# Suffix sums of the log decays: one fp32 matmul per tile, or two fp32r matmuls on parts made by GpSimd

## The chip, the cores and the metric

The kernel runs on all 8 cores of one Trainium2 chip, each core on its own share of the rows, with no exchange between them. The metric is the device time in microseconds of the slowest core.

## The reference, cut to what matters

One block of a hybrid encoder: 2048 frames of width 1024 and 16 meta tokens, a combined projection, sliding-window attention beside gated linear attention (GLA), an output projection and a gated feed-forward network. The change lies in the GLA part. Per token and key column there is a log decay, and each key is weighted by the exponential of the sum of the log decays behind it:

```
log_a = log_sigmoid(z_g @ w_gla_gate + b_gla_gate) / 16
G = cumsum(log_a)                      # along the tokens of a chunk
k_dec = k * exp(G_tot - G)             # G_tot - G: the suffix sum
dS = einsum('thk,thv->hkv', k_dec, v)  # what a chunk adds to the state
S = exp(G_tot) * S + dS
```

## The kernel before

Each core owns 256 rows (2 tiles of 128) and computes by itself the GLA state that all tokens ahead of its rows leave behind. These are the prefix: 14 full tiles of 128 rows and an edge tile of 30 (PRE = 15), walked from the newest to the oldest. Row 0 of each full tile holds no token: it carries the sum of the log decays of all tiles walked before, so that one matmul with a triangular matrix of ones over 16 (`later`) gives the suffix sums over tile and carry together.

Nearly all large matmuls are split by hand: an operand is written as a high part of type fp32r and a low part (the remainder, also fp32r), and three fp32r matmuls (high by high, low by high, high by low) stand for one fp32 matmul. ScalarE (ACT) rounds the high part, VectorE (DVE) subtracts to make the low part. The suffix sum is an exception: both its operands are fp32.

The engines' programs are written out by hand, one in-order list per engine, joined by semaphores. In the stage of the prefix, step j works on tile n = j + 2 (tiles 0 and 1 are the core's own), and in it:

- TensorE (PE) computes keys and gate inputs of tile n (`kz`, L1306 to L1308, 24 matmuls, with the transpose of z of tile n-1, L1418, in the middle), the gate of tile n-1 (L1424), the suffix sum of tile n-2 (`suffix`, L1446), and the outer products of tile n-3 (`outer`, L1462 to L1464, 12 matmuls of 512 columns).
- ACT copies out the keys (L561), takes Abs, Exp and Ln of the gate (L569 to L573) and Exp of the suffix sum (`decays`, L580), rounds the tile's rows (`prep_tok`, L554) and features (`prep_hi`, L522), and squares and takes the root for the norm.
- DVE splits z (L921, L924), writes the log decays `la` over `u` (`log_gate`, L939) and the carry into their row 0 (L950), makes the decayed keys and their two parts (`decayed_k`, L962, L967, L969), copies the turned z (L931), and makes the low parts of features (`prep_lo`, L901) and rows (`tok_lo`, L911), then the norm's Newton step (L887 to L891). In a few steps other work lies between: L1021 and L1032 (scales of the attention part and of the gates), L876 (the low part of a weight unit).

GpSimd (POOL) does one thing in the whole kernel, at its start: it copies the norm gains (L445). SyncE (SP) issues all loads.

Of the kernel before, what the change touches and what calls it, by code (L numbers as in the profile page):

```python
# [16 lines left out]
F32 = mybir.dt.float32  # L17
F32R = mybir.dt.float32r
BF16 = mybir.dt.bfloat16
ALU = mybir.AluOpType  # L20
# [3 lines left out]
P = 128  # L24
# [5 lines left out]
TILES = OWN // P  # L30
# [7 lines left out]
KEYW = GLA_HEADS * DK  # L38
# [11 lines left out]
OLD = slice(EDGE_OLD, P)  # L50
TAU = 16.0

NT = TILES + PRE
# [65 lines left out]
def build(nc, dram):  # L119
    with ExitStack() as sems:  # L120
        def sem(name):
            return sems.enter_context(nc.semaphore(name))

        program(nc, sem, dram)


def program(nc, sem, dram):
# [11 lines left out]
    later_chunk, fold, later, later_old = (cst[:, HEAD_CST + i * P:HEAD_CST + (i + 1) * P] for i in range(4))  # L139
# [11 lines left out]
    sums = [stat[:, 56 + 8 * t:64 + 8 * t] for t in range(TILES)]  # L151
# [19 lines left out]
    def sbuf1(name, shape, dt=F32):  # L171
        return first.enter_context(nc.sbuf_tensor(name, shape, dt))
# [35 lines left out]
    k_n = [sbuf1(f"k_n{i}", [P, KZW]) for i in range(3)]  # L208
    u = [sbuf1(f"u{i}", [P, KEYW]) for i in range(2)]
    la = u  # L210
    gate_raw = u[0][0:Z_STACK, :]

    with ExitStack() as early:
# [33 lines left out]
    ZB, SUF = B[2], B[3]  # L247
# [9 lines left out]
    gain_ok, rope_in, turn_in, cst_in = sem("gain_ok"), sem("rope_in"), sem("turn_in"), sem("cst_in")  # L257
# [4 lines left out]
    x_hi_ok, x_lo_ok, x_sq, t_hi_ok, t_lo_ok = (sem(n) for n in ("x_hi_ok", "x_lo_ok", "x_sq", "t_hi_ok", "t_lo_ok"))  # L262
    eps_ok, x_ln, x_y_ok, x_newton = sem("eps_ok"), sem("x_ln"), sem("x_y_ok"), sem("x_newton")
    a1_mm, q_mm, v_mm, r_mm, kz_mm = (sem(n) for n in ("a1_mm", "q_mm", "v_mm", "r_mm", "kz_mm"))
    a1_ev, q_ev, v_ev, r_ev, kz_ev = (sem(n) for n in ("a1_ev", "q_ev", "v_ev", "r_ev", "kz_ev"))
    z_hi_ok, z_lo_ok, zt_mm, zt_ok = sem("z_hi_ok"), sem("z_lo_ok"), sem("zt_mm"), sem("zt_ok")
    gate_mm, abs_ok, exp_ok, ln_ok = sem("gate_mm"), sem("abs_ok"), sem("exp_ok"), sem("ln_ok")
    la_ok = sem("la_ok")
    suf_mm, dec_ok, carry_ok, kd_ok, kd_hi_ok = (
        sem(n) for n in ("suf_mm", "dec_ok", "carry_ok", "kd_ok", "kd_hi_ok"))  # L270
    outer_mm = sem("outer_mm")
# [24 lines left out]
    CONSTS = 2  # L296
# [17 lines left out]
    def x_count(pi):  # L314

        return TILES + pi + 1
# [125 lines left out]
    def gpsimd(pool):  # L442

        pool.wait_ge(raw_in[0], 16)
        pool.tensor_copy(gains[:, :], raw[0][:, 512:512 + 3 * KT]).then_inc(gain_ok, 1)  # L445

    def unit_target(n):
        name = UNITS[n][0]
        if name[0] == "KZ":
            k = 2 * name[1]  # L450
            return (kz_hi[:, k:k + 2, :].rearrange("p k c -> p (k c)"), kz_lo[:, k:k + 2, :].rearrange("p k c -> p (k c)"))
        slot = RING_INDEX[name] % RING
        return wh[slot][:, :], wl[slot][:, :]
# [850 lines left out]
    def tensor(pe):  # L1304
# [121 lines left out]
        def suffix(n):  # L1426

            i = n % 2
            if n < TILES:
                if n == 0:  # L1430
                    pe.wait_ge(kz_ev, TILES)
                else:
                    pe.wait_ge(dec_ok, n)
                pe.wait_ge(la_ok, n + 1)
                pe.wait_ge(cst_in, 16 * CONSTS)
                pe.matmul(SUF[:, 0:KEYW], later_chunk, la[i][:, :], start=True, stop=True)
                for g in range(2):
                    e = pe.matmul(SUF[:, KEYW + 2 * g:KEYW + 2 * g + 2], la[i][:, g * P:g * P + P], in_chunk, start=True,
                                  stop=True)
                e.then_inc(suf_mm, 1)  # L1440
                return
            pe.wait_ge(dec_ok, n)
            pe.wait_ge(la_ok, n + 1)
            pe.wait_ge(carry_ok, n - TILES + 1)
            rows, sums = (OLD, later_old) if n == NT - 1 else (slice(0, P), later)
            pe.matmul(SUF[:, 0:KEYW], sums[rows, :], la[i][rows, :], start=True, stop=True).then_inc(suf_mm, 1)  # L1446

        def outer(j, g):

# [60 lines left out]
        for i in range(2 * TILES):  # L1510
            turn_p(i)
            own("R", i, B[0:2], r_mm, (0,))
            if i + 1 < 2 * TILES:
                scores(i + 1)
            if i % 2 == 0:
                turn_z(i // 2)
            own("R", i, B[0:2], r_mm, (1,))
            attend(i)
            if i % 2 == 0:
                gate(i // 2)  # L1520
            elif i == 1:
                suffix(0)


        suffix(TILES - 1)
        for j in range(PRE):
            n = j + TILES
            kz(n, n - 1 if j else None)
            if j >= 1:
                gate(n - 1)  # L1530
            if j >= 2:
                suffix(n - 2)
            if j == 2:

                pe.wait_ge(att_sq, TILES)
                pe.wait_ge(cst_in, 16 * CONSTS)
                pe.matmul(FOLD, fold, a_ss, start=True, stop=True).then_inc(fold_mm, 1)
            if j >= 3:
                outer(j - 3, 0)
                outer(j - 3, 1)  # L1540
# [51 lines left out]
        for half in range(2):  # L1592
            pe.wait_ge(at_lo_ok, 3 + half)
            rows = slice(half * CHUNK, half * CHUNK + CHUNK)
# [158 lines left out]
    with everything, nc.Block() as block:  # L1753
        @block.sync
        def _(sp):
            sync(sp)

        @block.gpsimd
        def _(pool):
            gpsimd(pool)  # L1760

        @block.scalar
        def _(act):
            scalar(act)

        @block.vector
        def _(dve):
            vector(dve)

        @block.tensor  # L1770
        def _(pe):
            tensor(pe)
# [110 lines left out]
```

## Time and profile before

| what | value |
|---|---|
| median of 3 runs | 425.47 us (424.96 to 426.36) |
| the profiled execution's own time | 426.02 us |
| its slowest core, first to last instruction | 424.2 us |
| PE, DVE, ACT, POOL busy on it | 401.2, 279.8, 264.2, 0.6 us |
| spans of the 8 cores | 419.2 to 424.2 us |

All stages of the kernel lie one behind the other on PE: projections of the core's own rows with attention (to about 89 us), the prefix (to about 190 us), the output projection with the linear attention, and the feed-forward network (from about 240 us). Times in the rows further down are microseconds from the first instruction of the core named.

### The profile page before, as it was taken

What the parts mean: (1) busy time and instruction counts of PE and PEld (TensorE: products, weight loads), DVE (VectorE), ACT (ScalarE), POOL (GpSimd) and SP (SyncE); (2) the same over time, 40 slices, a digit from 0 to 9 for tenths busy, and PEclk for the clock granted to TensorE, in tenths of its full rate; (3) what the DMA queues carried; (4) which work ended last, traced back from release to release, by engine and by line L of the source; (5) the groups of instructions that cost most, each with busy time, mean ns of one, the idle gap of its engine ahead of it and who ended that gap; (6) DMA issues with size and microseconds to landing.
All of it is one profiled execution on the core that took longest, in us unless ns stands there. A gap on an engine that the chain in (4) does not pass through costs nothing.

```text
span 424.2 us, 6015 instructions; the slowest of 8 cores (419.2 to 424.2 us)
## 1 busy us (share of the span) xinstructions
PE 401.2 (95%) x2131; PEld 333.6 (79%) x2131; DVE 279.8 (66%) x564; ACT 264.2 (62%) x524; POOL 0.6 (0%) x5
## 2 busy tenths in 40 slices
PE   3799999998999999999899999999999999999993
PEld 2587787787988989878678888888888899888882
DVE  3568966479798999977658675755756564644324
ACT  4488459789888898556364956456464734633313
POOL 0000000000000000000000000000000000000000
PEclk9999999999999999998999999999999999999999
DMA  7998194068556644126615475656363566476002
GB/s 204 266 284 263 53 258 188 2 198 281 168 164 212 216 156 147 52 73 206 218 51 195 138 267 193 200 173 221 115 215 124 182 260 198 198 249 198 2 0 100
DMA packets 21454, 73.04 MB, mean 172 GB/s; under 512 B 2384, under 2 KB 2864, under 8 KB 21424
## 3 DMA queue, kind: packets, MB, share of 16 engines
q1 hardware_dynamic: 21424, 72.66, 52.3%
q8 instruction: 17, 0.28, 0.3%
q14 instruction: 13, 0.11, 0.1%
HBM read 71.60 MB, written 1.05 MB: 171 GB/s over the span
## 4 chain that ended last, share of the span: by engine, by line
PE 71%; DVE 10%; DMA 8%; ACT 6%; issue 3%; SPq 1%; DVEq 0%; ACTq 0%
PE bank L1671 10%; PE bank L1670 10%; PE bank L1669 10%; DMA raw<-w_in 7%; PE bank L1728 5%; PE bank L1726 5%; PE bank L1727 5%; PE bank L1462 3%; PE bank L1464 3%; PE bank L1463 3%; DVE wl L876 2%; PE bank L1308 2%; PE bank L1306 2%; PE bank L1307 2%; ACT wh L504 2%
## 5 line engine op out<-in xcount | busy, mean ns | idle before, releaser
L876 DVE SCALAR_TENSOR_TENSOR wl<-raw,gains,wh 128x512 fp32r<-128x512 f32 (+2 forms) x143 | 98.3, 746 | 36.3 <-ACT wh L504 36.3
L504 ACT ACTIVATE wh<-raw,gains 128x512 fp32r<-128x512 f32 (+2 forms) x143 | 91.9, 714 | 21.8 <-DMA raw<-w_in 10.0
L1669 PE MATMUL bank<-wh,ht_hi 128*128 128x512 f32 (+1 forms) x192 | 72.7, 379 | 0.0
L1671 PE MATMUL bank<-wl,ht_hi 128*128 128x512 f32 (+1 forms) x192 | 72.3, 376 | 0.0
L1670 PE MATMUL bank<-wh,ht_lo 128*128 128x512 f32 (+1 forms) x192 | 72.2, 376 | 0.0
L1671 PEld LDWEIGHTS bank<-wl,ht_hi 128*128 128x128 f32 x192 | 36.2, 189 | 7.0
L1669 PEld LDWEIGHTS bank<-wh,ht_hi 128*128 128x128 f32 x192 | 36.2, 189 | 6.9
L1670 PEld LDWEIGHTS bank<-wh,ht_lo 128*128 128x128 f32 x192 | 36.2, 189 | 6.9
L874 DVE TENSOR_TENSOR wl<-raw,wh 128x1024 fp32r<-128x1024 f32 x22 | 26.6, 1222 | 21.7 <-ACT wh L502 21.4
L1335 PE MATMUL bank<-wh,x_hi 128*128 128x512 f32 (+1 forms) x72 | 29.3, 407 | 10.1 <-DVE wl L876 10.1
L502 ACT ACTIVATE wh<-raw 128x1024 fp32r<-128x1024 f32 x22 | 22.8, 1058 | 22.2 <-PE bank L1728 17.2
L1306 PE MATMUL bank<-kz_hi,p_hi 128*128 128x272 f32 x120 | 35.9, 299 | 0.0
L1726 PE MATMUL bank<-wh,a_hi 128*128 128x512 f32 x88 | 34.8, 396 | 0.0
L1728 PE MATMUL bank<-wl,a_hi 128*128 128x512 f32 x88 | 34.8, 395 | 0.0
L1727 PE MATMUL bank<-wh,a_lo 128*128 128x512 f32 x88 | 34.8, 395 | 0.0
L1308 PE MATMUL bank<-kz_hi,p_lo 128*128 128x272 f32 x120 | 34.7, 289 | 0.0
L1307 PE MATMUL bank<-kz_lo,p_hi 128*128 128x272 f32 x120 | 34.6, 289 | 0.0
L1338 PE MATMUL bank<-wl,x_hi 128*128 128x512 f32 (+1 forms) x72 | 28.0, 389 | 0.0
L1337 PE MATMUL bank<-wh,x_lo 128*128 128x512 f32 (+1 forms) x72 | 27.9, 388 | 0.0
L1462 PE MATMUL bank<-x_hi,kd_hi 128*128 128x512 f32 (+1 forms) x60 | 26.0, 433 | 1.0 <-DVE stat L1012 1.0
L1335 PEld LDWEIGHTS bank<-wh,x_hi 128*128 128x128 f32 x72 | 13.9, 193 | 14.8 <-DVE wl L876 12.4
L820 ACT ACTIVATE a_hi<-bank 128x512 fp32r<-128x512 f32 (+1 forms) x12 | 6.1, 560 | 28.5 <-PE bank L1682 28.5
(213 smaller groups left out, 752.8 us busy)
## 6 DMA issues: line engine op xcount, KB each, us to landing
raw<-w_gu SPq DMA_DIRECT2D x44, 512.0 KB, 4.6
raw<-w_down SPq DMA_DIRECT2D x22, 512.0 KB, 4.5
raw<-w_in SPq DMA_DIRECT2D x19, 512.0 KB, 7.6
raw_f<-pre_feat SPq DMA_DIRECT2D x16, 512.0 KB, 4.6
raw_t<-pre_tok SPq DMA_DIRECT2D x16, 512.0 KB, 4.8
raw<-w_out SPq DMA_DIRECT2D x8, 512.0 KB, 4.4
raw<-w_kz SPq DMA_DIRECT2D x4, 272.0 KB, 2.7
raw_f<-own_feat SPq DMA_DIRECT2D x4, 256.0 KB, 5.7
```

Source lines behind the costliest of these rows:

```text
L504: e = act.activation(hi[:, o:o + w], raw[n % RAW_SLOTS][:, o:o + w], ACT.Copy, scale=g)
L876: e = dve.scalar_tensor_tensor(out=lo[:, c], in0=raw[n % RAW_SLOTS][:, c], scalar=g, in1=hi[:, c].bitcast(F32), op0=ALU.mult, op1=ALU.subt ...
L1306: pe.matmul(out, hi, w_hi, start=start, stop=False)
L1307: pe.matmul(out, hi, w_lo, start=False, stop=False)
L1308: return pe.matmul(out, lo, w_hi, start=False, stop=stop)
L1335: pe.matmul(bank[:, 0:width], hi, w_hi, start=k == 0, stop=False)
L1669: pe.matmul(bank[:, 0:w], hi, w_hi, start=k == 0, stop=False)
L1670: pe.matmul(bank[:, 0:w], lo, w_hi, start=False, stop=False)
L1671: e = pe.matmul(bank[:, 0:w], hi, w_lo, start=False, stop=k == KT - 1)
L1726: pe.matmul(out, hi, w_hi, start=k == 0, stop=False)
L1727: pe.matmul(out, lo, w_hi, start=False, stop=False)
L1728: return pe.matmul(out, hi, w_lo, start=False, stop=k == HT - 1)
```

## The change

For the 14 full prefix tiles, POOL now waits until `la` and its carry row are written, copies `la` to `la_hi` (fp32 to fp32r), and then subtracts, `la_lo` = `la` - `la_hi`. Both are double-buffered. PE waits for `la_lo` as well, and runs two fp32r matmuls, on `la_hi` and on `la_lo`, with an fp32r copy of `later` that POOL makes once. The suffix sums of tiles 0 and 1 and of the edge tile stay single fp32 matmuls.

```diff
--- before.py
+++ after.py
@@ -208,6 +208,9 @@
     k_n = [sbuf1(f"k_n{i}", [P, KZW]) for i in range(3)]
     u = [sbuf1(f"u{i}", [P, KEYW]) for i in range(2)]
     la = u
+    la_hi = [sbuf1(f"la_hi{i}", [P, KEYW], F32R) for i in range(2)]
+    la_lo = [sbuf1(f"la_lo{i}", [P, KEYW], F32R) for i in range(2)]
+    later_r = sbuf1("later_r", [P, P], F32R)
     gate_raw = u[0][0:Z_STACK, :]
 
     with ExitStack() as early:
@@ -265,7 +268,7 @@
     a1_ev, q_ev, v_ev, r_ev, kz_ev = (sem(n) for n in ("a1_ev", "q_ev", "v_ev", "r_ev", "kz_ev"))
     z_hi_ok, z_lo_ok, zt_mm, zt_ok = sem("z_hi_ok"), sem("z_lo_ok"), sem("zt_mm"), sem("zt_ok")
     gate_mm, abs_ok, exp_ok, ln_ok = sem("gate_mm"), sem("abs_ok"), sem("exp_ok"), sem("ln_ok")
-    la_ok = sem("la_ok")
+    la_ok, la_hi_ok, la_lo_ok, later_r_ok = sem("la_ok"), sem("la_hi_ok"), sem("la_lo_ok"), sem("later_r_ok")
     suf_mm, dec_ok, carry_ok, kd_ok, kd_hi_ok = (
         sem(n) for n in ("suf_mm", "dec_ok", "carry_ok", "kd_ok", "kd_hi_ok"))
     outer_mm = sem("outer_mm")
@@ -443,6 +446,21 @@
 
         pool.wait_ge(raw_in[0], 16)
         pool.tensor_copy(gains[:, :], raw[0][:, 512:512 + 3 * KT]).then_inc(gain_ok, 1)
+        pool.wait_ge(cst_in, 16 * CONSTS)
+        pool.wait_ge(x_lo_ok, x_count(TILES))
+        pool.wait_ge(v_mm, TILES - 1)
+        pool.tensor_copy(later_r[:, :], later).then_inc(later_r_ok, 1)
+
+
+        for n in range(TILES, NT - 1):
+            i, j = n % 2, n - TILES
+            pool.wait_ge(la_ok, n + 1)
+            pool.wait_ge(carry_ok, j + 1)
+            if j >= 2:
+                pool.wait_ge(suf_mm, n - 1)
+            pool.tensor_copy(la_hi[i][:, :], la[i][:, :]).then_inc(la_hi_ok, 1)
+            pool.wait_ge(la_hi_ok, j + 1)
+            pool.tensor_tensor(la_lo[i][:, :], la[i][:, :], la_hi[i][:, :].bitcast(F32), ALU.subtract).then_inc(la_lo_ok, 1)
 
     def unit_target(n):
         name = UNITS[n][0]
@@ -1442,8 +1460,13 @@
             pe.wait_ge(dec_ok, n)
             pe.wait_ge(la_ok, n + 1)
             pe.wait_ge(carry_ok, n - TILES + 1)
-            rows, sums = (OLD, later_old) if n == NT - 1 else (slice(0, P), later)
-            pe.matmul(SUF[:, 0:KEYW], sums[rows, :], la[i][rows, :], start=True, stop=True).then_inc(suf_mm, 1)
+            if n == NT - 1:
+                pe.matmul(SUF[:, 0:KEYW], later_old[OLD, :], la[i][OLD, :], start=True, stop=True).then_inc(suf_mm, 1)
+                return
+            pe.wait_ge(later_r_ok, 1)
+            pe.wait_ge(la_lo_ok, n - TILES + 1)
+            pe.matmul(SUF[:, 0:KEYW], later_r[:, :], la_hi[i][:, :], start=True, stop=False)
+            pe.matmul(SUF[:, 0:KEYW], later_r[:, :], la_lo[i][:, :], start=False, stop=True).then_inc(suf_mm, 1)
 
         def outer(j, g):
```

PE at the end of an ordinary step of the prefix. `kz_hi`, `kz_lo` are the split weights of keys and gate inputs, `p_hi`, `p_lo` the split features; `cst` holds `later`; `x_hi`, `x_lo` here are the split rows. Before:

```order
L1306 MATMUL bank<-kz_hi,p_hi 128x272
L1307 MATMUL bank<-kz_lo,p_hi 128x272
L1308 MATMUL bank<-kz_hi,p_lo 128x272
L1424 MATMUL bank<-gate_w,z_t 128x256 [waits zt_ok]
L1446 MATMUL bank<-u,cst 128x256 [waits carry_ok,la_ok,dec_ok]
L1462 MATMUL bank<-x_hi,kd_hi 128x512 [waits t_lo_ok,kd_ok]
L1463 MATMUL bank<-x_lo,kd_hi 128x512
L1464 MATMUL bank<-x_hi,kd_lo 128x512
L1462 MATMUL bank<-x_hi,kd_hi 128x512
```

With the change:

```order
L1324 MATMUL bank<-kz_hi,p_hi 128x272
L1325 MATMUL bank<-kz_lo,p_hi 128x272
L1326 MATMUL bank<-kz_hi,p_lo 128x272
L1442 MATMUL bank<-gate_w,z_t 128x256 [waits zt_ok]
L1468 MATMUL bank<-la_hi,later_r 128x256 [waits later_r_ok,carry_ok,la_lo_ok,la_ok,dec_ok]
L1469 MATMUL bank<-la_lo,later_r 128x256
L1485 MATMUL bank<-x_hi,kd_hi 128x512 [waits t_lo_ok,kd_ok]
L1486 MATMUL bank<-x_lo,kd_hi 128x512
L1487 MATMUL bank<-x_hi,kd_lo 128x512
L1485 MATMUL bank<-x_hi,kd_hi 128x512
```

One fp32 matmul has become two fp32r ones with the same place in the order; the first has two waits more, `later_r_ok` and `la_lo_ok`. What stands before and after it is as it was.

POOL, from its copy of the gains on; before, that copy was its last instruction:

```order
L448 COPY gains<-raw 128x24 [waits raw_in0]
L452 CAST later_r<-cst 128x128 [waits v_mm,x_lo_ok,cst_in]
L461 CAST la_hi<-u 128x256 [waits carry_ok,la_ok]
L463 ISA
L463 TENSOR_TENSOR la_lo<-u,la_hi 128x256 [waits la_hi_ok]
L461 CAST la_hi<-u 128x256 [waits carry_ok,la_ok]
L463 TENSOR_TENSOR la_lo<-u,la_hi 128x256 [waits la_hi_ok]
L461 CAST la_hi<-u 128x256 [waits suf_mm,carry_ok,la_ok]
L463 TENSOR_TENSOR la_lo<-u,la_hi 128x256 [waits la_hi_ok]
```

The pair of copy and subtraction comes 14 times. From the third on the copy also waits for the suffix sum two tiles back, which frees the buffer. The orders of DVE and ACT are unchanged.

## Rows read from the trace of the kernel before

**Rows 1.** The page of the slowest core: its span, then busy time by engine
```profile
span 424.2 us, 6015 instructions; the slowest of 8 cores (419.2 to 424.2 us)
PE 401.2 (95%) x2131; PEld 333.6 (79%) x2131; DVE 279.8 (66%) x564; ACT 264.2 (62%) x524; POOL 0.6 (0%) x5
```
**Rows 2.** Windows: length, then PE, PEld, DVE, ACT, POOL busy, clock, DMA
```profile
150.00:160.00 10.00, 10.00 (x65) 9.19 (x64) 8.94 (x24) 8.99 (x18) 0.00 (x0) 1.00 0.58 192
```
**Rows 3.** Timeline of PE, start of `kz` and end of a step: start, length
```profile
151.31 0.29 PE L1306 MATMUL bank<-kz_hi,p_hi 128*128 128x272 f32 x1
...
154.44 0.29 PE L1424 MATMUL bank<-gate_w,z_t 96*128 96x256 f32 x1
154.56 0.60 PE L1446 MATMUL bank<-u,cst 128*128 128x256 f32 x2
154.81 0.58 PE L1462 MATMUL bank<-x_hi,kd_hi 128*128 128x512 f32 x1
155.23 0.39 PE L1463 MATMUL bank<-x_lo,kd_hi 128*128 128x512 f32 x1
```
**Rows 4.** The chain of waits, 90 to 200 us: first and last L1446, one gate
```profile
108.42 0.43 PE bank L1446 x2
...
121.25 0.29 DVE z_t L931
121.59 0.39 PE bank L1424
...
178.41 0.43 PE bank L1446 x2
```
**Rows 5.** Timeline of VectorE in one step, from the carry on
```profile
151.54 0.41 DVE L950 TENSOR_SCALAR u<-bank 1x256 f32<-1x256 f32 x1
151.88 0.46 DVE L962 SCALAR_TENSOR_TENSOR k_n<-k_n,stat,u 128x256 f32<-128x256 f32 x1
152.38 0.35 DVE L967 TENSOR_SCALAR kd_hi<-k_n,stat 128x256 fp32r<-128x256 f32 x1
...
153.17 0.28 DVE L931 CAST z_t<-bank 96x128 fp32r<-96x128 f32 x1
```
**Rows 6.** Waits from 85 to 230 us: total, times, longest
```profile
DVE p_lo L901 <- ACT p_hi L522: 3.0, 5, 0.6
```
**Rows 7.** VectorE groups by form, 110 to 176 us: busy, mean ns, idle before
```profile
L969 DVE SCALAR_TENSOR_TENSOR kd_lo<-k_n,stat,kd_hi 128x256 fp32r<-128x256 f32 x10 | 4.8, 485 | 0.4
L876 DVE SCALAR_TENSOR_TENSOR wl<-raw,gains,wh 128x1024 fp32r<-128x1024 f32 x2 | 2.6, 1278 | 0.0
```
**Rows 8.** Timelines of VectorE and GpSimd at the start, core 7
```profile
4.48 0.69 DVE L896 TENSOR_TENSOR x_lo<-raw_f,x_hi 128x512 fp32r<-128x512 f32 x1 [3.18 <-ACT x_hi L515]
5.19 0.20 POOL L445 COPY gains<-raw 128x24 f32<-128x24 f32 x1 [4.74 <-DMA raw<-first_unit]
```
**Rows 9.** The same on core 6
```profile
4.75 0.69 DVE L896 TENSOR_TENSOR x_lo<-raw_f,x_hi 128x512 fp32r<-128x512 f32 x1 [3.45 <-ACT x_hi L515]
4.82 0.68 POOL L445 COPY gains<-raw 128x24 f32<-128x24 f32 x1 [4.37 <-DMA raw<-first_unit]
```
**Rows 10.** Timeline, core 5: first carry row, its suffix sum, the one two later
```profile
94.18 0.27 DVE L947 MEMSET u<- 1x256 f32 x1
...
95.97 0.60 PE L1446 MATMUL bank<-u,cst 128*128 128x256 f32 x2
...
108.26 0.60 PE L1446 MATMUL bank<-u,cst 128*128 128x256 f32 x2
```
**Rows 11.** Loads: a table load of ScalarE; DMA issues, KB each, us to landing
```profile
0.74 1.28 ACT L488 ACT_TABLE_LOAD   x1 [0.74 <-PEq L1876]
...
raw_f<-own_feat SPq DMA_DIRECT2D x4, 256.0 KB, 5.7
```
**Rows 12.** Timeline around a suffix sum in a step where VectorE is late
```profile
145.92 0.41 DVE L950 TENSOR_SCALAR u<-bank 1x256 f32<-1x256 f32 x1
...
148.12 0.60 PE L1446 MATMUL bank<-u,cst 128*128 128x256 f32 x2
```

## The prediction

> **What bounds the kernel.** I read the page, then the windows, the timeline of PE, the chain of waits, the timeline of DVE, and last the little there is of GpSimd. On the slowest core PE is busy for 401.2 of 424.2 us [rows 1]. In the stage of the prefix it is busy without a gap, at a granted clock of 1.00, and DVE for 8.94 of 10 us [rows 2]. So a microsecond taken off PE here is worth a microsecond only if DVE keeps up, and DVE has about one tenth in hand.
>
> The chain of waits says where it does not keep up. In the steps with extra work on DVE, the gate matmul L1424 waits for the turned z (L931) and the chain comes to PE through DVE, as at 121.25 us [rows 4]. Five of the nine steps between 114 and 174 us have such extra work (L1021, L1032, three times L876). What DVE has left is its wait for `p_hi`: 3.0 us in five waits of 0.6 [rows 6], one of which opens the stretch, so 2.4 us inside it.
>
> **What is taken off PE.** The fp32 suffix sum shows as 0.43 us on the chain [rows 4]. In the timeline it starts at 154.56; the matmul behind it, L1462, is followed by L1463 at 155.23, and 512 columns take 0.23 a piece, so it holds PE for 155.23 - 154.56 - 0.23 = 0.44 us [rows 3]. The new matmuls have the form of the gate matmul, fp32r with 256 columns, which holds PE for 0.12 us (154.44 to 154.56) [rows 3]. Two are 0.24: a saving of 0.20 us per tile. Ten full tiles' sums lie on the chain, from 108.42 to 178.41 [rows 4]; 2.0 us is therefore the most that this part can bring, not 14 x 0.2. In a step that is paced through DVE the saving is not seen at all.
>
> **What GpSimd takes.** Alone, its copy of 24 columns takes 0.20 us, on core 7, where it begins once DVE's subtraction has ended [rows 8]. Columns cost: DVE's two-input operation grows from 485 to 1278 ns between 256 and 1024 columns, 1.03 ns each [rows 7]. At that rate 256 columns are 0.27 us on top of some 0.15 of start, for copy and subtraction each. That is the low bound; for the high one I let the subtraction, with its two inputs, take twice the time per column, 0.54. The Trainium skill (GPSIMD Engine Reference, section 3.1) gives about 2.6 cycles per element for a two-input operation on GpSimd, so 0.56 us here as an estimate.
>
> The pair has to be done between the carry and the suffix sum. The carry row ends at 146.33 and the sum starts at 148.12 where DVE is late [rows 12], so 1.79 us; elsewhere 154.56 - 151.95 = 2.61 [rows 3, 5]. Alone the pair fits, with 0.4 + 0.4 to 0.7 us.
>
> **What it takes from DVE.** On core 6 the same 24-column copy takes 0.68 us. It begins at 4.82, while DVE runs a subtraction of two SBUF operands (4.75 to 5.44), and ends at 5.50, 0.06 behind it [rows 9]. The copy was held until DVE was through. The trace has no DVE operation that starts behind a running copy, so the reverse has to be bounded: none, or the whole of GpSimd's data time. The Trainium skill (SBUF — State Buffer, "two separate sides") says that the two share a port pair that either one locks for its whole instruction. By that rule the reverse hold is full; without it the sum would be that of the third rival.
>
> I take a hold in both directions. Right behind the carry DVE runs L962, L967, L969 [rows 5], all reading SBUF, two of them with two tensors. GpSimd's copy waits for L962, then holds L967 for 0.27; the subtraction waits for L967, then holds L969 for 0.27 to 0.54. So each step costs DVE D = 0.54 to 0.81 us; I take 0.7. The pair ends at about 152.34 + 0.3 + 0.35 + 0.5 = 153.5, within 1.6 us of the carry, and the suffix sum itself hardly waits. What comes late is the turned z (L931), so PE waits ahead of L1424.
>
> With D = 0.7, DVE has 9 x 0.7 = 6.3 us more to do in the stretch and 2.4 us to take it from: **+3.9 us**. PE's saving in these nine steps is hidden behind that. Below D = 0.27 (2.4 / 9) nothing would be lost.
>
> **The first pair.** GpSimd's order has one more instruction, an "ISA" at L463, once, ahead of the first subtraction. I take it for a load of the code that the subtraction needs. The trace has no such load; its bounds are the table load of ScalarE, 1.28 us, and a transfer from HBM, 5.7 us for 256 KB at the start [rows 11]. Code must come from HBM, so I take 5.7. The Trainium skill (GPSIMD Engine Reference, section 2.1) gives about 6 us for the first call after a load; by it the sum below is 0.3 higher.
>
> GpSimd reaches it once the first carry row is cleared at 94.45 [rows 10]. So `la_lo` of the first tile is there at 94.45 + 0.4 + 5.7 + 0.5 = 101.0 instead of the sum's start at 95.97. Of these 5.1 us some is absorbed: from this sum to that of two tiles later the kernel before takes 12.29 us (95.97 to 108.26) [rows 10], where PE itself has only two of `kz` with the gate (151.31 to 154.44 is 3.13, and 0.12, each [rows 3]), two short sums and one `outer` (12 x 0.23), together 9.7. Held up only by PE, it arrives at 110.7, 2.5 us later than before: **+2.5 us**. Keys, rows and gates of the next tiles run on meanwhile, and a hold of DVE here falls into that wait.
>
> **The end.** Two sums on the chain behind the stretch, at 174 and 178.41, save 0.2 each: **-0.4 us**. `later_r` is one small copy before the stage starts: nothing, hidden by all else. The two more waits of PE's matmul are on semaphores set long before or counted above. Behind the prefix all else moves with PE.
>
> **The sum.** 3.9 + 2.5 - 0.4 = +6.0 us on the profiled execution's 426.02 us (424.2 from first to last instruction, 1.8 around it). That execution is 0.55 above the median of the runs, 425.47, so the forecast is 425.47 + 6.0 = 431.5 us. From the bounds (D 0.54 to 0.81, load 1.3 to 5.7, of which up to 2.6 us are absorbed wholly) it runs from 427.9 to 432.5, and to 434.5 if the load takes 2 us longer under the DMA traffic.
>
> **Rivals.** A measurement of this kernel can tell about 0.3%, 1.3 us, from no change: 424.2 to 426.7.
>
> 1. GpSimd gives way and never gets between DVE's operations. Then DVE loses nothing, but where it runs without a gap (L962, L967, L969, then L901 and L911 of 1.2 us) the subtraction ends a further 1.2 us later, some 2.9 us behind the carry, against 1.6 to 1.8 at hand. In the five late steps PE waits 1.2 us ahead of the sum: +6.0, with the load (+2.5) and 0.5 of savings +8.0, so 433.5; if it is held by both of them in some steps, up to 436.5. For it speaks that the one pair seen is of this kind [rows 9]; against it, that DVE's next operation waits for a semaphore, in which a queued copy gets in. Chance 0.17.
>
> 2. Hold as forecast, but no load to speak of, because the ISA row is a small thing like the one at the program's start. Then one D of 0.7 falls on the chain at 101 us, less three savings of 0.2: 3.9 + 0.7 - 0.6 = +4.0, so 429.5. Chance 0.10.
>
> 3. The load, but no hold of DVE (D below 0.27). The nine steps give -0.9 (a saving in each step that PE paces, none where the gate waits for L931), the end -0.4, the load +2.5: +1.2, so 426.7, on the edge of what can be told. Chance 0.15.
>
> 4. Neither: GpSimd's pair fits into the 1.79 us, and DVE is not touched. It decides when D is below 0.27 and the pair ends within 1.6 us. Then PE's shorter sums show: -0.9 in the nine steps, -0.4 at the end, -0.2 ahead of them, 1.5 of the possible 2.0 us: 424.0, faster. For it speaks that PE is without a gap [rows 2]; against it, the held copy [rows 9] and the ISA row. Chance 0.08.
>
> **Chances and range.** The forecast has 0.50. Slower by over 0.3% are the forecast, rivals 1 and 2 and half of 3, together 0.84, of which I give 0.02 to holds too small to show: 0.82. Within 0.3% are those, the other half of 3 and a quarter of 4: 0.12. Faster is the rest of 4: 0.06. The range leaves rival 4 out below and the worst of rival 1 above: 425.5 to 436.5.
>
> **What would show it.** Right: POOL copies and subtractions of 0.4 us and more whose ends follow DVE's by 0.06; L967 and L969 starting later behind L962, or recorded longer, by 0.5 to 0.8 together; L1424 waiting for L931 in most steps, and the time from the sum at about 120 to that at about 180 longer by some 4 us; one gap of 5 us on PE ahead of the first L1468, the stage 2.5 us late by the third sum. Wrong: DVE's three operations as close as before; no gap at the first sum; PE waiting at L1468 for `la_lo` in later steps (rival 1); or two new matmuls that hold PE for more than 0.3 us together, which would take the saving away but leave the rest.

## The result and the profile after

The changed kernel takes 429.67 us (median of 8 runs, 429.02 to 431.16) against 425.95 for the kernel before in the same sessions: a ratio of 1.0091, 95% interval 1.0071 to 1.0111. Two executions more, of 451.6 and 469.2 us, in which one die was granted a lower clock throughout, are left out. It is slower, by 3.7 to 3.9 us where 6.0 were forecast. The profiled execution takes 430.18 us, its slowest core 428.4 from first to last instruction. The page, span and busy time by engine:

```profile
span 428.4 us, 6075 instructions; the slowest of 8 cores (421.9 to 428.4 us)
PE 402.9 (94%) x2131; PEld 335.4 (78%) x2131; DVE 285.6 (67%) x564; ACT 264.9 (62%) x524; POOL 23.1 (5%) x34
```

DVE runs the same 564 instructions as before, and is busy for 5.8 us more [rows 1]. Most of that is the hold, recorded as longer operations: twelve `kd_lo` at 0.92 instead of 0.48 us are 5.3 us of it. The number of PE's records stays at 2131, since the fp32 matmul was recorded as two.

Each time a suffix sum starts is a post by which the stage can be cut. PE's timeline, the first matmul of the sums of the first, third, fourth, thirteenth and fourteenth full tile:

```profile
98.51 0.36 PE L1468 MATMUL bank<-la_hi,later_r 128*128 128x256 f32 x1 [2.18 <-POOL la_lo L463]
...
110.81 0.28 PE L1468 MATMUL bank<-la_hi,later_r 128*128 128x256 f32 x1
...
117.10 0.28 PE L1468 MATMUL bank<-la_hi,later_r 128*128 128x256 f32 x1
...
178.19 0.34 PE L1468 MATMUL bank<-la_hi,later_r 128*128 128x256 f32 x1
...
182.51 0.36 PE L1468 MATMUL bank<-la_hi,later_r 128*128 128x256 f32 x1
```

Before, the third sum came at 108.26 [rows 10] and the thirteenth at 174.07, 65.81 us apart, and the third was 12.41 us behind the gate matmul of the second step (95.85 to 108.26). In the table below and in the experiments, "start" is this first stretch, "ten steps" the second.

| stretch | before | after | difference |
|---|---|---|---|
| start: gate of the second step to the third sum | 12.41 | 96.04 to 110.81, 14.77 | +2.36 |
| ten steps: third to thirteenth sum | 65.81 | 67.38 | +1.57 |
| end: thirteenth sum to the edge tile's gate | 6.01 | 178.19 to 184.22, 6.03 | +0.02 |

Together +3.95 us on this core; the medians differ by 3.7, the spans by 4.2. The ten steps are alike on all eight cores (65.79 to 65.83 us before, 67.27 to 67.47 after), the start is not, as shown below. Each difference has its rows. At the start, the timelines of DVE and of GpSimd:

```profile
94.95 1.21 DVE L919 TENSOR_TENSOR p_lo<-raw_f,p_hi 128x1024 fp32r<-128x1024 f32 x1
96.08 1.21 DVE L929 TENSOR_TENSOR x_lo<-raw_t,x_hi 128x1024 fp32r<-128x1024 f32 x1
97.21 0.35 DVE L905 SCALAR_TENSOR_TENSOR stat<-stat 128x1 f32<-128x1 f32 x1
...
97.79 0.59 DVE L909 SCALAR_TENSOR_TENSOR stat<-stat 128x1 f32<-128x1 f32 x1
```

```profile
94.78 2.78 POOL L461 CAST la_hi<-u 128x256 fp32r<-128x256 f32 x1 [42.05 <-DVE u L965]
97.64 0.73 POOL L463 TENSOR_TENSOR la_lo<-u,la_hi 128x256 fp32r<-128x256 f32 x1
100.05 0.40 POOL L461 CAST la_hi<-u 128x256 fp32r<-128x256 f32 x1 [1.69 <-DVE u L968]
```

The same copy takes 0.40 us where DVE stands idle (100.05) and 2.78 us where DVE runs `p_lo` and `x_lo`. It ends at 97.56, 0.27 behind the end of `x_lo` at 97.29. An estimate of what its 256 columns take is 0.22 us, from the GpSimd copies of 128 and 256 columns (0.29 and 0.40 us). So its data moved only behind `x_lo`: between `p_lo` and `x_lo`, which follow each other without idle time, it did not get in. In turn DVE's tiny L905 and L909, 0.15 us otherwise, are held behind GpSimd. PE waits 2.18 us for the first `la_lo`.

The wait does not reach the third sum whole, and it has a second cost. The windows from 90 to 110 us, in the form of [rows 2] (the granted clock is third from the right): core 5 before, then core 0 and core 5 of the changed kernel, and of core 5 the stretch from 99.6 us:

```profile
90.00:110.00 20.00, 17.64 (x118) 15.95 (x118) 18.00 (x44) 18.36 (x41) 0.00 (x0) 1.00 0.80 255
90.00:110.00 20.00, 15.78 (x107) 14.41 (x107) 17.76 (x42) 17.09 (x39) 5.92 (x6) 1.00 0.75 247
90.00:110.00 20.00, 16.47 (x106) 15.29 (x105) 16.60 (x39) 16.84 (x35) 5.91 (x6) 0.91 0.74 249
99.60:102.80 3.20, 3.20 (x16) 3.18 (x16) 1.34 (x3) 3.14 (x6) 1.13 (x2) 0.50 0.84 317
```

And PE's first and third sum on core 0:

```profile
96.96 0.36 PE L1468 MATMUL bank<-la_hi,later_r 128*128 128x256 f32 x1 [2.18 <-POOL la_lo L463]
...
108.42 0.28 PE L1468 MATMUL bank<-la_hi,later_r 128*128 128x256 f32 x1
```

From the gate to the first sum all eight cores take 2.45 to 2.47 us instead of 0.12. On cores 0, 1, 6 and 7 the clock stays at 1.00, and from the first to the third sum they take 11.46 us instead of 12.29: 0.83 us of the delay is absorbed, and their start is 1.50 us longer. On cores 2, 3, 4 and 5 the clock falls to 0.50, the lower of its two levels (1.2 of 2.4 GHz), for some 3 us about 1 us after the wait of PE; they take 11.84 to 12.90 us there, and their starts are 1.9 to 2.9 us longer. So of the +2.36 us of core 5, the slowest, 1.50 are the hold and 0.86 the lower clock behind it.

In a later step, DVE and then GpSimd:

```profile
142.17 0.47 DVE L980 SCALAR_TENSOR_TENSOR k_n<-k_n,stat,u 128x256 f32<-128x256 f32 x1
142.67 0.38 DVE L985 TENSOR_SCALAR kd_hi<-k_n,stat 128x256 fp32r<-128x256 f32 x1
143.09 0.92 DVE L987 SCALAR_TENSOR_TENSOR kd_lo<-k_n,stat,kd_hi 128x256 fp32r<-128x256 f32 x1
143.93 0.28 DVE L949 CAST z_t<-bank 96x128 fp32r<-96x128 f32 x1
```

```profile
142.37 0.54 POOL L461 CAST la_hi<-u 128x256 fp32r<-128x256 f32 x1 [6.26 <-DVE u L957]
142.99 0.74 POOL L463 TENSOR_TENSOR la_lo<-u,la_hi 128x256 fp32r<-128x256 f32 x1
```

Three things are to be seen. The copy is held by L980 (two tensors) and ends 0.27 behind it. `kd_hi` (one tensor and a scalar per partition) runs beside the copy's data at 0.38 instead of 0.35 us [rows 5]: it is hardly held. `kd_lo` (two tensors) takes 0.92 instead of 0.48 us, and ends 0.28 behind GpSimd's subtraction: it is held until that is through. GpSimd gets in behind L980, where `kd_hi` comes next, and its subtraction starts 0.10 us ahead of `kd_lo`. The hold of a step is 0.44 + 0.03 = 0.47 us. What it does to PE is in the waits:

```profile
PE bank L1442 <- DVE z_t L949: 2.3, 5, 0.5
PE bank L1468 <- POOL la_lo L463: 2.2, 1, 2.2
```

PE's only long wait for GpSimd is at the start; later it waits for the turned z, which stands behind `kd_lo` on DVE.

### The profile page after: what moved, and what is told of

Read it like the earlier page. It is cut to its first block, busy times and chain, and to the rows that moved or that the text cites. A ratio compares the mean times of both kernels' runs of the same rounds, so it can differ in the third digit from the quotient of the medians.

```text
span 428.4 us, 6075 instructions; the slowest of 8 cores (421.9 to 428.4 us)
## 1 busy us (share of the span) xinstructions
PE 402.9 (94%) x2131; PEld 335.4 (78%) x2131; DVE 285.6 (67%) x564; ACT 264.9 (62%) x524; POOL 23.1 (5%) x34
## 3 DMA queue, kind: packets, MB, share of 16 engines
HBM read 71.60 MB, written 1.05 MB: 170 GB/s over the span
## 4 chain that ended last, share of the span: by engine, by line
PE 62%; DVE 17%; DMA 8%; issue 5%; ACT 4%; SPq 1%; POOL 1%; DVEq 0%; ACTq 0%; POOLq 0%
PE bank L1694 10%; PE bank L1693 10%; PE bank L1692 10%; DMA raw<-w_in 7%; PE bank L1750 5%; PE bank L1749 5%; PE bank L1751 5%; DVE wl L894 3%; DVE x_lo L929 2%; DVE p_lo L919 2%; PE bank L1485 2%; PE bank L1589 2%; ACT wh L522 2%; PE bank L1487 2%; PE bank L1486 2%
## 5 line engine op out<-in xcount | busy, mean ns | idle before, releaser
L1485 PE MATMUL bank<-x_hi,kd_hi 128*128 128x512 f32 (+1 forms) x60 | 23.9, 399 | 0.5 <-DVE stat L1030 0.5
```

## Experiments

Each was timed in five rounds beside the kernel before on the same chip. Ratios are to that kernel, with the 95% interval; start and ten steps are differences to 12.41 and 65.81 us. The first four that follow (PE's part, GpSimd's part, the pair ahead of time, the DVE that makes way) ran on a chip that granted TensorE a lower clock on average, 0.93 to 0.97 with the kernel before as well (436.35 us), but between 110 and 175 us the slowest core of each had 1.00, so their ten steps can be compared.

### One part alone: PE's shorter sums

```diff
-            dve.scalar_tensor_tensor(out=la[i][:, :], in0=ZB[:, G_COLS], ...
+            to = la_hi if TILES <= n < NT - 1 else la
+            dve.scalar_tensor_tensor(out=to[i][:, :], in0=ZB[:, G_COLS], ...
...
-            pe.wait_ge(la_lo_ok, n - TILES + 1)
-            pe.matmul(SUF[:, 0:KEYW], later_r[:, :], la_lo[i][:, :], start=False, stop=True).then_inc(suf_mm, 1)
+            pe.matmul(SUF[:, 0:KEYW], later_r[:, :], la_hi[i][:, :], start=False, stop=True).then_inc(suf_mm, 1)
```

(GpSimd's pairs are gone, and the carry too is written into `la_hi`.)

> The two fp32r matmuls without GpSimd's pairs: DVE writes the log decays and the carry straight into la_hi as fp32r (the first carry row by a multiplication with 0), and both matmuls read la_hi. Left out: the low part; the sums come out doubled. It shows what PE's side brings alone. As I worked it out: -1.5 us (0.9965), with two matmuls holding PE for 0.24 instead of 0.44 us, and not the 2.8 us (0.9934) of 14 x 0.2. If the fp32r pair is no shorter: 1.000.

Measured: 0.9969 (0.9950 to 0.9988). PE's timeline, third, fourth and thirteenth sum:

```profile
109.15 0.28 PE L1459 MATMUL bank<-la_hi,later_r 128*128 128x256 f32 x1
...
115.40 0.28 PE L1459 MATMUL bank<-la_hi,later_r 128*128 128x256 f32 x1
...
174.24 0.35 PE L1459 MATMUL bank<-la_hi,later_r 128*128 128x256 f32 x1
```

The step from the third to the fourth sum, which PE paces, takes 6.25 us, before 6.46: 0.21 saved, as worked out. All ten together save 65.81 - 65.09 = 0.72: the five steps with extra work on DVE save nothing, since the gate matmul waits for z_t there, the five others 0.09 to 0.21 each. The shorter sums are real, and worth about 1.3 us (0.5 to 2.1 by the interval) of the 2.8 that 14 x 0.2 promises.

### The other part alone: GpSimd's pairs, used by nobody

```diff
         def decays(n):
             act.wait_ge(suf_mm, n + 1)
+            if TILES <= n < NT - 1:
+                act.wait_ge(la_lo_ok, n - TILES + 1)
...
-            pe.wait_ge(later_r_ok, 1)
-            pe.wait_ge(la_lo_ok, n - TILES + 1)
-            pe.matmul(SUF[:, 0:KEYW], later_r[:, :], la_hi[i][:, :], start=True, stop=False)
-            pe.matmul(SUF[:, 0:KEYW], later_r[:, :], la_lo[i][:, :], start=False, stop=True).then_inc(suf_mm, 1)
+            rows, sums = (OLD, later_old) if n == NT - 1 else (slice(0, P), later)
+            pe.matmul(SUF[:, 0:KEYW], sums[rows, :], la[i][rows, :], start=True, stop=True).then_inc(suf_mm, 1)
```

> GpSimd's pairs as in the changed kernel, but PE does the one fp32 matmul of before and does not wait for them; only ScalarE waits for la_lo before it overwrites the log decays. Hold of DVE by the subtraction (0.46 us a step: kd_lo at 0.92 instead of 0.48 us): nine steps cost 9 x 0.46 less 2.4 us of DVE's idle time and no shorter sum helps, so +2 to +2.7 us, 1.005 to 1.0065, with kd_lo still at 0.92. If the hold costs nothing and only PE's wait for GpSimd does: 1.000, within 0.002.

Measured: 1.0075 (1.0050 to 1.0101). `kd_lo` is at 0.92 us, the ten steps take 68.08, +2.27 us, and the start is +0.94, which I had put at next to nothing; so the ratio is somewhat above the forecast. The start's share is a hold of DVE too:

```profile
100.26 0.35 DVE L907 SCALAR_TENSOR_TENSOR stat<-stat 128x1 f32<-128x1 f32 x1
...
100.84 0.60 DVE L911 SCALAR_TENSOR_TENSOR stat<-stat 128x1 f32<-128x1 f32 x1
```

These two operations of the norm take 0.64 us more together than without GpSimd (0.15 and 0.16), and PE then waits 1.09 instead of 0.46 us ahead of the transpose of z; ahead of the first outer products it waits 0.3 us more, 1.34 instead of 1.05. ScalarE waits for `la_lo` in none of the ten steps by the trace. So PE waits for nothing of GpSimd's and the kernel is still slower: the hold of DVE is a cost of its own. +2.27 with the long sums and -0.72 for the short ones alone give +1.55; the changed kernel has +1.57.

### Is the first pair late because of a load?

First a pair ahead of time:

```diff
         pool.tensor_copy(later_r[:, :], later).then_inc(later_r_ok, 1)
+        pool.tensor_copy(la_hi[0][:, 0:P], later).then_inc(la_warm, 1)
+        pool.wait_ge(la_warm, 1)
+        pool.tensor_tensor(la_lo[0][:, 0:P], later, la_hi[0][:, 0:P].bitcast(F32), ALU.subtract).then_inc(la_warm, 1)
+        pool.wait_ge(la_warm, 2)
```

> The changed kernel, with one more copy and subtraction of 128 columns on GpSimd right behind its copy of `later`, some 40 us ahead of the stage, so that any code they need is there by then. Theory L (the first pair is late because code is loaded for it): the first la_hi copy falls from 2.78 to about 0.4 us, the first suffix sum comes about 2.2 us earlier, and the time falls to about 1.004 of the kernel before. Theory Y (the copy is held while DVE runs its two 1.2 us subtractions back to back, and ends 0.27 us behind them): the first copy stays at 2.8 us, and the time at 1.009.

Measured: 1.0084 (1.0051 to 1.0117). GpSimd's timeline:

```profile
52.83 0.29 POOL L454 CAST la_hi<-cst 128x128 fp32r<-128x128 f32 x1
53.20 0.45 POOL L456 TENSOR_TENSOR la_lo<-cst,la_hi 128x128 fp32r<-128x128 f32 x1
95.18 2.74 POOL L466 CAST la_hi<-u 128x256 fp32r<-128x256 f32 x1 [41.53 <-DVE u L970]
```

The copy is as long as without it, and the very first subtraction follows its copy by 0.08 us. There is no load that the kernel pays for in this stage. Then a DVE that makes way:

```diff
                 if j <= FILL:
                     turned_z(n)
+                    if j == 1:
+                        dve.wait_ge(la_lo_ok, 1)
                     prep_lo(n + 3)
```

> The changed kernel, but in the second step of the prefix DVE waits for the first la_lo before it starts its two 1.2 us subtractions. Theory Y: the first la_hi copy takes 0.4 us, the pair is through at about 96.0 us, the first suffix sum is on time, DVE is 1.2 us later in a place where it is not what PE waits for: about -2 us against the changed kernel, 1.004 to 1.005. Theory L: the copy stays at 2.8 us, DVE waits for all of it, and the time is 1.009 or more.

Measured: 1.0076 (1.0047 to 1.0104). The rows are GpSimd's, and PE's second sum:

```profile
95.66 0.40 POOL L461 CAST la_hi<-u 128x256 fp32r<-128x256 f32 x1 [42.35 <-DVE u L965]
96.14 0.74 POOL L463 TENSOR_TENSOR la_lo<-u,la_hi 128x256 fp32r<-128x256 f32 x1
...
101.61 1.96 POOL L461 CAST la_hi<-u 128x256 fp32r<-128x256 f32 x1 [4.74 <-DVE u L968]
103.66 0.72 POOL L463 TENSOR_TENSOR la_lo<-u,la_hi 128x256 fp32r<-128x256 f32 x1
104.52 0.36 PE L1470 MATMUL bank<-la_hi,later_r 128*128 128x256 f32 x1 [1.43 <-POOL la_lo L463]
```

The mechanism is confirmed, the copy takes 0.40 us. The time is not what I expected: DVE, 1.1 us later against the gate matmul, now runs `p_lo` and L980 beside the copy of the second pair, which takes 1.96 us, and PE waits there. The start is +1.64 us on all eight cores, all at a clock of 1.00 from 90 to 110 us. That is no less than the +1.50 of the changed kernel's cores at full clock; what is spared is the lower clock. The interval does not tell this version from the changed kernel.

The plain way is to leave GpSimd out of the first two full tiles:

```diff
-        for n in range(TILES, NT - 1):
+        for n in range(TILES + 2, NT - 1):
...
+            if n < TILES + 2:
+                pe.matmul(SUF[:, 0:KEYW], later, la[i][:, :], start=True, stop=True).then_inc(suf_mm, 1)
+                return
```

> The changed kernel, but the first two full tiles keep the fp32 matmul, and GpSimd's pairs begin with the third. Takes away the 2.4 us by which the first pair, held behind DVE's two 1.2 us subtractions, makes the first sum late; the nine steps stay at +1.6 us. So +1.6 us, 1.003 to 1.004, and the third sum comes within 0.2 us of the kernel before. If the early delay were made up for later anyhow: 1.009.

Measured: 1.0041 (1.0022 to 1.0060); start 12.40, ten steps +1.56. The start's share is gone, the other one stays.

### What in a pair holds DVE

```diff
-            pool.tensor_tensor(la_lo[i][:, :], la[i][:, :], la_hi[i][:, :].bitcast(F32), ALU.subtract).then_inc(la_lo_ok, 1)
+            pool.tensor_copy(la_lo[i][:, :], la[i][:, :]).then_inc(la_lo_ok, 1)
```

> The changed kernel with GpSimd's subtraction replaced by a second copy of the log decays (left out: the low part; the sums come out near doubled). If what holds DVE's kd_lo is the time in which GpSimd moves data, a copy (0.40 us alone, against 0.73) holds it some 0.3 us less: kd_lo at 0.6 instead of 0.92, and the nine steps lose nothing (9 x 0.15 is less than the 2.4 us of idle time), so 1.6 us less than the changed kernel, about 1.005. If only a GpSimd operation with two inputs holds DVE, kd_lo is at 0.48. If GpSimd's work does not matter for DVE: 1.009 as before.

Measured: 1.0029 (1.0008 to 1.0049), ten steps -0.29 us. The rows of one step:

```profile
140.92 0.40 POOL L463 CAST la_lo<-u 128x256 fp32r<-128x256 f32 x1
141.04 0.56 DVE L987 SCALAR_TENSOR_TENSOR kd_lo<-k_n,stat,kd_hi 128x256 fp32r<-128x256 f32 x1
```

`kd_lo` is held for 0.08 us, less than expected, and the time is lower than expected by about half the width of its interval. A GpSimd copy holds DVE's two-input operation too, but only for what is left of it when `kd_lo` starts; the subtraction is 0.33 us longer, and the hold 0.36.

```diff
             pool.tensor_tensor(la_lo[i][:, :], la[i][:, :], la_hi[i][:, :].bitcast(F32), ALU.subtract).then_inc(la_lo_ok, 1)
+            pool.tensor_tensor(la_dummy[:, :], la[i][:, :], la_hi[i][:, :].bitcast(F32), ALU.subtract).then_inc(la_done, 1)
```

(ScalarE, and GpSimd's next copy, wait for `la_done`.)

> The changed kernel with a second subtraction on GpSimd right behind the first, into a tile that nobody reads; la_lo is signalled by the first, as before, and ScalarE waits for the second before it overwrites the log decays. If DVE's throughput in the nine steps is what bounds them, and each subtraction takes its 0.44 us from DVE, the hold per step grows to 0.8 to 1.0 us: 9 x 0.9 less 2.4 = +5.7 against the 1.6 of the changed kernel, so 4 us more, about 1.018. If DVE has time to spare at that place (kd_lo was the only operation that could be held): 1.009 to 1.010.

Measured: 1.0151 (1.0117 to 1.0184), ten steps +3.80 us: more than the changed kernel's 1.57, less than expected.

```profile
142.95 0.74 POOL L467 TENSOR_TENSOR la_lo<-u,la_hi 128x256 fp32r<-128x256 f32 x1
143.05 0.92 DVE L994 SCALAR_TENSOR_TENSOR kd_lo<-k_n,stat,kd_hi 128x256 fp32r<-128x256 f32 x1
143.64 0.92 POOL L468 TENSOR_TENSOR la_dummy<-u,la_hi 128x256 fp32r<-128x256 f32 x1
...
144.09 1.54 DVE L926 TENSOR_TENSOR p_lo<-raw_f,p_hi 128x1024 fp32r<-128x1024 f32 x1
```

The second subtraction holds `p_lo` by 0.33 us (1.54 against 1.21), not by 0.44, since it runs in part beside z_t, which comes from PSUM and is not held. The sum 9 x D - 2.4 gives 4.8 us with D = 0.47 + 0.33 = 0.80; the nine steps (116.33 to 179.66 against 59.35) cost 4.0, which is 5 x 0.80. The table at the end of the experiments shows why.

### Where the subtraction may not go

```diff
             pool.wait_ge(la_hi_ok, j + 1)
+            if j >= 1:
+                pool.wait_ge(kd_ok, n)
```

> The changed kernel, but GpSimd's subtraction waits until DVE is through with kd_lo. kd_lo is back at 0.48 us. Then it meets p_lo and x_lo, 1.2 us each. If GpSimd comes first, p_lo is held by some 0.4 us and nothing is won or lost: 1.009. If DVE comes first, as with the first pair, the subtraction waits for both in the late steps, PE waits some 3 us ahead of five sums, and the time is above 1.025.

Measured: 1.0461 (1.0421 to 1.0501). The waits of PE, and the first step in which it goes wrong:

```profile
PE bank L1470 <- POOL la_lo L465: 14.4, 6, 3.1
```

```profile
127.31 1.21 DVE L921 TENSOR_TENSOR p_lo<-raw_f,p_hi 128x1024 fp32r<-128x1024 f32 x1
127.34 2.90 POOL L465 TENSOR_TENSOR la_lo<-u,la_hi 128x256 fp32r<-128x256 f32 x1 [0.81 <-DVE kd_lo L989]
128.44 1.21 DVE L931 TENSOR_TENSOR x_lo<-raw_t,x_hi 128x1024 fp32r<-128x1024 f32 x1
129.58 0.68 DVE L907 SCALAR_TENSOR_TENSOR stat<-stat 128x1 f32<-128x1 f32 x1
```

A start 0.03 us behind `p_lo` costs GpSimd both long operations. Between `p_lo` and `x_lo` it does not get in; behind them it holds L907, 0.68 us for one column. The +4.6%, some 19.7 us, are more than PE's waits of 14.4 us: part of the rest is again the clock, which falls to 0.50 after such gaps and is 0.94 on average over the late steps:

```profile
110.00:175.00 65.00, 59.29 (x349) 52.55 (x347) 50.31 (x117) 48.60 (x101) 14.35 (x16) 0.94 0.50 160
```

### The order on DVE

```diff
             dve.tensor_scalar(kd_hi[j % 2][:, :], k, r_of(n), None, ALU.mult).then_inc(kd_hi_ok, 1)
+            if between is not None:
+                turned_z(between)
             dve.wait_ge(kd_hi_ok, 2 * j + 2)
...
-                decayed_k(n - 2)
-            if j > FILL or j == 0:
+                decayed_k(n - 2, n if j > FILL else None)
+            if j == 0:
                 turned_z(n)
```

In the changed kernel:

> The changed kernel with the copy of the turned z (L949, from PSUM) moved between kd_hi and kd_lo on DVE, in the steps after the third. It would fill the time in which kd_lo is held, and the gate matmul gets z 0.5 us or more earlier. If the hold of kd_lo ahead of z_t is what the nine steps pay: 1.2 to 1.6 us less than the changed kernel, 1.005 to 1.006; the first sum stays 2.4 us late. If DVE's throughput alone counts and not the order: no change, 1.009.

and in the kernel before, as the control:

> The kernel before with the same move of z_t alone, as the control of the last one. In five of nine steps the gate matmul waits for z_t there, 1.3 us in all by the times of the sums; so 0.997 to 0.999. If it is 1.000 or more, what the last run shows is due to GpSimd's hold alone.

Measured: 1.0060 (1.0038 to 1.0081) and 0.9996 (0.9982 to 1.0009). The ten steps take 64.97 and 64.95 us: -0.84 with the pairs and -0.86 without. But both gave back at the end. In the control DVE waits for the turned z ahead of `kd_lo` in the last step, and the fourteenth to the fifteenth sum takes 6.77 instead of 6.18. With the pairs it is the thirteenth to the fourteenth sum, 4.73 instead of 4.18, as PE waits for the last pair. Hence the same without the last step (`n if FILL < j < PRE - 1`), in the kernel before:

> The kernel before with z_t between kd_hi and kd_lo in all steps from the fourth on but the last, where the move made z_t come 0.55 us later. The nine steps gain 0.86 as in the control, and the end no longer gives it back: 0.998. If the gain is lost further on anyway: 1.000.

and in the changed kernel, with the pairs from the third full tile on:

> GpSimd's pairs from the third full tile on and z_t between kd_hi and kd_lo but in the last step: both repairs of the changed kernel. The first sums as before, the nine steps at -0.8, the end at 0 to -0.2: 0.998. If it is no better than the kernel before with z_t moved (sent with it), the shorter sums bring nothing even when what GpSimd disturbs is repaired, because DVE is then the bound.

Measured: 0.9968 (0.9947 to 0.9988) and 0.9991 (0.9968 to 1.0013). The ten steps take 64.89 and 64.90 us. The first is the fastest complete version that was run, and it has no GpSimd in it; its last step is at 6.16. The second is not told from the kernel before; at the end its PE still waits for GpSimd:

```profile
176.69 0.73 POOL L463 TENSOR_TENSOR la_lo<-u,la_hi 128x256 fp32r<-128x256 f32 x1
...
177.57 0.36 PE L1473 MATMUL bank<-la_hi,later_r 128*128 128x256 f32 x1 [0.47 <-POOL la_lo L463]
```

That the ten steps are alike to 0.01 us with long and with short sums is a balance of two things. The table parts them into the five that have extra work on DVE (ending at the fifth, eighth, ninth, eleventh and thirteenth sum) and the five others, as differences to the kernel before:

| version | five with extra work on DVE | five others |
|---|---|---|
| short sums alone | +0.02 | -0.74 |
| pairs alone | +2.32 | -0.05 |
| changed kernel | +2.26 | -0.69 |
| with a second subtraction | +4.16 | -0.36 |
| z_t ahead of `kd_lo`, no pairs | -0.94 | +0.02 |
| z_t ahead of `kd_lo`, pairs | -0.19 | -0.72 |

The hold is paid in full where DVE already sets the pace (2.26 / 5 = 0.45 us a step), and next to nothing of it elsewhere; the shorter sum shows only elsewhere. With z_t ahead of `kd_lo` and no pairs, nine of the ten steps take 6.44 to 6.48 us, which is PE's own pace with the long sum. With the pairs the hold still costs at least (0.94 - 0.19) / 5 = 0.15 us in each of the five, and the shorter sums pay for that.

## Why the prediction was right, and where it was not

- **PE is without a gap, but DVE sets the worth of a microsecond.** Right: PE's part alone brought 1.3 us of 2.8.
- **0.20 us a tile.** Right: 0.21 from the third to the fourth sum, which PE paces.
- **The hold goes both ways.** Right, and shown by `kd_lo` and by the part with unused pairs. For operations with two tensors the rule of the Trainium skill (SBUF — State Buffer, "two separate sides") agrees with the trace: whichever is in keeps the other out to its end. The Trainium skill (GPSIMD Engine Reference, section 3.1) puts a two-input operation at 2.6 cycles per element, as an estimate 2.2 ns at the 1.2 GHz it counts with; from 0.45 us at 128 and 0.73 at 256 columns it is 2.2 ns each here, which agrees with it.
- **D = 0.7 us a step: too high.** I let the copy hold `kd_hi` for 0.27; it held it for 0.03. And the subtraction holds for 0.44, as it starts 0.1 ahead of `kd_lo`. D was 0.47, below the low bound of 0.54, because both bounds took the copy's hold for given. The nine steps (59.35 before, 61.09 after) cost +1.74 instead of +3.9. This is the term that was mis-sized.
- **9 x D - 2.4: the form was wrong too.** With D = 0.47 it gives +1.8, and that this is near +1.74 is chance: the same D with the long sums costs +2.27 in these steps, and D = 0.80 costs 4.0 instead of 4.8. DVE's idle time cannot be carried from a step that has it to one that has none. The five steps with extra work pay the hold in full (+2.26), the four others do not pay it, and there the shorter sum, which I had put at nothing, shows (-0.52).
- **The first pair, +2.5 us for a load: the mechanism was wrong.** No load shows. The copy is held behind `p_lo` and `x_lo`, the mechanism of my first rival at one place: the first sum is 2.35 us late, not 5.1, and 0.83 of that is absorbed, not 2.6. On core 5 the clock at 0.50 behind PE's wait, of which I said nothing, adds 0.86, together +2.36. That the sizes agree is chance. I had worked out the hold for the later steps alone, where DVE runs `kd_hi` and `kd_lo` behind the carry; in the first steps `p_lo` comes there, as the program says. So little was absorbed because PE is not all that bounds this stretch: with the short sums alone it takes 12.26 us instead of 12.29, while PE waits 0.67 us ahead of the transpose of z and 1.23 ahead of the first outer products.
- **The end, -0.4: it was 0.0.** The pair of the last full tile comes too late there by about what the sums save. The lower end from the bounds, 427.9, leaves this term out: 425.47 + 2.5 - 0.4 is 427.5.
- **Rival 1** (GpSimd gives way) happens for the first pair, and in three of the ten steps, at 2.90 us, once the subtraction is moved behind `kd_lo`. In the changed kernel's other steps GpSimd gets in beside `kd_hi` and is ahead of `kd_lo`. **Rival 2** was right that no load shows, and its 429.5 lies next to the result, but by luck: with a D that was too high, and without the delay of the first pair. **Rivals 3 and 4** have no hold, and there is one.

What stays open: what the ISA row does; whether `kd_hi` is let through because it reads one tensor or for another reason, as no run changed its form; what decides that a waiting GpSimd gets in behind `x_lo` but not behind `p_lo`; and why the same wait of PE lowered the clock on four cores and not on the other four.

## What to carry to other kernels

Moving elementwise work to an idle GpSimd is not free for VectorE: for each operation look at what VectorE runs at that moment. In these runs GpSimd did not get in between two long two-input operations that follow each other without idle time, and where it did, the next one was held until it was through; an operation that reads PSUM, put there, filled part of that time (the hold then cost at least 0.15 us a step, instead of 0.45). Idle time of VectorE absorbs a hold only in the step that has it. A saving on the busiest engine is worth only as many steps as that engine paces: count them on the chain of waits before changing anything, and try the order of the engine that paces the others first. A wait that the busiest engine did not have before can also lower its clock: look at the granted clock of every core behind it.

## What the runs showed of the hardware

- A GpSimd operation's record includes its wait for VectorE: the same 256-column copy is 0.40, 0.53, 1.96 or 2.78 us, and ends 0.25 to 0.27 us behind VectorE's last two-input operation if it was held.
- Holding is not by size: VectorE's 1-column operations, 0.15 us otherwise, took 0.35 and 0.59 us, and 0.68 us in the version with the late subtraction.
- VectorE's one-tensor operation from SBUF with a scalar per partition ran beside GpSimd's copy at 0.38 instead of 0.35 us.
- A wait of 2.18 us on TensorE, in a stage where it is otherwise busy, was followed on four of eight cores by some 3 us at a granted clock of 0.50, and on the other four by none.
